# Who scales and shifts the normalised rows between the mixer and the second feed-forward: VectorE or GpSimd

## The chip, the cores and the metric

The kernel runs on one core of a Trainium2 chip: TensorE (PE in the profile), VectorE (DVE), ScalarE (ACT), GpSimd (POOL) and the queue engine SyncE (SP), with 16 DMA engines. The metric is the time of one execution on the device in microseconds (us). A time given without a unit in the text is in us; positions such as "at 1853.57" are counted from the first instruction of the profiled execution.

## What is computed

The reference is one layer of a diffusion backbone: 1024 latent and 128 context tokens of width 1024. Three sub-layers, each closed by a layer norm over `ALPHA * x + ...`:

```python
x = layer_norm(ALPHA * x + 0.5 * g1 * swiglu(x * (1.0 + sc1) + sh1, w_f1_in, w_f1_out), ln_g[0], ln_b[0])
y, aux = mixer(x * (1.0 + sc2) + sh2)
x = layer_norm(ALPHA * x + g2 * y, ln_g[1], ln_b[1])
x = layer_norm(ALPHA * x + 0.5 * g3 * swiglu(x * (1.0 + sc3) + sh3, w_f2_in, w_f2_out), ln_g[2], ln_b[2])
```

The change touches the third line's layer norm. Its result is used twice: transposed, modulated and split in two 16-bit halves as the input of the second feed-forward, and, multiplied by `ALPHA`, as the residual that the second feed-forward's output is added to. For the first use the factors `ln_g[1]`, `ln_b[1]` are folded into the modulation columns, so the tile `Y` holds only the normalised rows `(x - mean) * rstd` when it is transposed. For the second use each row must still be multiplied by `ALPHA * ln_g[1]` and shifted by `ALPHA * ln_b[1]`.

## The kernel before

**Tiles.** The 1152 tokens are nine tiles of 128 rows; `Y[:, t, :]` is tile t, 128 partitions by 1024 fp32. A chunk is three tiles (384 columns of the transposed input). Weights and inputs are split in a high and a low 16-bit part, and every product is made of three matmul passes.

**Class `MixOut`** is the hand-over from the mixer to the second feed-forward. TensorE makes the mixer's output projection (line 1591) tile by tile, in halves of 512 columns. VectorE's program is `vector`: for each tile `gated` (line 1676, out of PSUM times the gate row), `sums` (line 1683 adds the residual, 1688 and 1689 take mean and variance), `residual` (1668, 1669: the next tile's residual times and plus a row), `unit` (1696: subtract the mean, times the root). GpSimd's program is `pool`: per tile two instructions on one column, 1758 and 1759, which make the reciprocal root that `unit` waits for. When `unit` has run, TensorE transposes the tile (line 142, `turn_piece`, eight pieces per chunk), ScalarE modulates it (164) and makes the high part (169), and VectorE makes the low part: `rest_pieces`, line 183, one `tensor_tensor` of 128x384 per piece with both inputs in SBUF. ScalarE may be at most two pieces ahead of `rest_pieces`, for it has two buffers.

**The step in question** is `affine(dve, *tiles)`: for each tile one `tensor_tensor` that multiplies `Y[:, t, :]` by the row `gB` (1705) and one that adds the row `bB` (1706). Before the first of them, both rows are multiplied by `ALPHA` (line 1747). A tile may be changed only when its transposes are done (`feeds[...].turned`). VectorE's program is written out by hand, and the nine calls stand in it one by one: tile 0 in the last round of `vector`, tiles 1 to 5 among the products of the feed-forward's group 0, tiles 6 to 8 in group 1 (`rows=True`).

**The feed-forward.** Eleven groups of two blocks. TensorE's order for group 0 is six block-and-chunk units n = 0 to 5 (`OPEN_ORDER`), each 48 matmuls of line 2010; the transposes of the last chunk (tiles 6 to 8) are woven into unit n=1, and units n=3 and n=5 need that chunk's low parts, all eight pieces of `rest_pieces` (`wait_columns`). Two PSUM bank pairs alternate between the units, so a unit waits for VectorE's `product` (2367 and a maximum, 124) of the unit two before it. Then group 1: `up(1,0,0)`, the spreads of maxima (119), `up(1,0,1)`, `up(1,0,2)`, and `down(0)` (line 2055), whose 18 half tiles go through three PSUM banks; VectorE adds each to `Y` (`add`, line 2402). These adds are the first reader of the scaled rows. Groups 2 to 10 run in a loop.

**VectorE between unit n=3 and `add`** in program order: `product(n=3)`; `win_scale(2)` (2323 to 2328) and, when ScalarE has made the high part (2190), `win_lo(2)` (2334); `wout_scale(0)`: twice a 128x2048 multiply (2342) and a maximum (124), then small steps; `product(n=4)`; `wout_lo(0)` (2359 twice); `product(n=5)`; `hidden_max(0)`; two `win_max` (124); then group 1's products, scales and low parts.

Of the kernel before, what the change touches and what calls it, by code (L numbers as in the profile page):

```python
# [16 lines left out]
ALU = mybir.AluOpType  # L17
# [9 lines left out]
KT = D // P  # L27
N_LAT, N_CTX = 1024, 128
TOK = N_LAT + N_CTX
NT = TOK // P  # L30
# [3 lines left out]
TPC = CH // P  # L34
# [12 lines left out]
ALPHA = 2.0 ** 0.25  # L47
# [1487 lines left out]
class MixOut:  # L1535


    def __init__(self, K, nc, place, banks, w_at, row_at, feed_at, res_at):
        self.K, self.nc = K, nc
        sem = lambda n: K.semaphore(f"mixout_{n}")  # L1540
        fixed = lambda name, shape, at, dt=F32: nc.alloc_sbuf_tensor_at(f"mixout_{name}", shape, dt, offset=at)
        assert w_at == MIX_W_AT
        self.split = K.split
        assert feed_at == MIX_FEED_AT
        self.gR, self.bR = fixed("residual_ln_g", [P, D], row_at), fixed("residual_ln_b", [P, D], row_at + 4096)
        tmp = [fixed(f"feed_{i}", [P, CH], feed_at + 1536 * i) for i in range(4)]
        self.st, self.mv, self.rs = place("mixout_stats", [P, 2, 6]), place("mixout_meanvar", [P, NT, 2]), place("mixout_rstd", [P, NT])
        self.half = place("mixout_minus_half", [P, 1])
        self.gate = place("mixout_gate_rows", [P, 2, D])
        self.gB, self.bB = place("mixout_ln_g_rows", [P, D]), place("mixout_ln_b_rows", [P, D])  # L1550
        self.xs = [fixed(f"residual_{i}", [P, D], res_at + 4096 * i) for i in range(2)]
        self.feeds = [Feed(K, None, nc, "mixout", K.Y, tmp[0:2], banks[0:4], 7, 6, ((0, 3), (3, 6))),
                      Feed(K, None, nc, "mixout_end", K.Y, tmp[2:4], banks[4:7], 7, 6, ((6, 9),))]
        self.py = banks[4:7]
        self.rows, self.affine_rows, self.res, self.res_used = (
            sem("rows_loaded"), sem("ln_rows_loaded"), [sem("residual_even"), sem("residual_odd")], sem("residual_used"))
        self.chain, self.pchain, self.y_ready, self.y_taken = (sem(n) for n in ("chain", "pool_chain", "y_ready", "y_taken"))
        self.bn, self.rstd, self.z = sem("bn_done"), sem("rstd_done"), sem("z_done")

    def load(self, sp):  # L1560

# [134 lines left out]
        self.nc.vector.tensor_scalar(Y[:, t, :], Y[:, t, :], self.mv[:, t, 0:1], self.rs[:, t:t + 1],  # L1696
                                     ALU.subtract, ALU.mult).then_inc(self.z, 1)

    def affine(self, dve, *tiles):

        Y = self.K.Y
        for t in tiles:
            dve.wait_ge(self.feeds[t // 6].turned, KT if t // TPC != 1 else 2 * KT)
            dve.wait_ge(self.z, t + 1)
            self.link(self.nc.vector.tensor_tensor(Y[:, t, :], Y[:, t, :], self.gB[:], ALU.mult))
            self.link(self.nc.vector.tensor_tensor(Y[:, t, :], Y[:, t, :], self.bB[:], ALU.add))

    def vector(self, dve, win_max, win_scale, win_lo):

        main = self.feeds[0]  # L1710
# [10 lines left out]
        for c, t in ((0, 3), (1, 6)):  # L1721
# [19 lines left out]
            self.gated(dve, t + 2, 1)  # L1741
            self.sums(dve, t + 2)
            self.residual(dve, t + 3)
            if c == 0:
                dve.wait_ge(self.affine_rows, 32)
                for rows in (self.gB, self.bB):
                    self.link(self.nc.vector.tensor_scalar(rows[:], rows[:], ALPHA, None, ALU.mult))
            else:
                self.affine(dve, 0)
            self.unit(dve, t + 2)  # L1750

    def pool(self, gp):

        nc, link = self.nc, Chain(gp, self.pchain)
        link(nc.gpsimd.memset(self.half[:], -0.5))
        for t in range(NT):
            gp.wait_ge(self.bn, t + 1)
            link(nc.gpsimd.tensor_scalar(self.rs[:, t:t + 1], self.mv[:, t, 1:2], EPS, None, ALU.add))
            nc.gpsimd.tensor_tensor(self.rs[:, t:t + 1], self.rs[:, t:t + 1], self.half[:], ALU.pow).then_inc(self.rstd, 1)


class Ending:
# [82 lines left out]
def ffn_phase(nc, K, place, banks, tag, w_in, w_out, unit_i, first=False, out_dst=None):  # L1845

    with ExitStack() as ctx:
        sem = lambda n: K.semaphore(f"{tag}_{n}")
        Y = K.Y
# [462 lines left out]
        def _(dve):  # L2312
# [96 lines left out]
            def group(i, par, n, fresh=False, last=False, at=None, late=None, brackets=False, rows=False):  # L2409
# [11 lines left out]
                hidden_lo(i - 1, 1 - par)  # L2421
                win_lo(i * GB + 1, 1)
                product(i, par, 0, 1)
                if rows:
                    mix.affine(dve, 6, 7, 8)
                product(i, par, 0, 2)
                if not last:
                    win_scale(i * GB + 2, 0)
# [4 lines left out]
                more = at is not None and at < 7 * Modulation.STEPS  # L2433
                if not fresh:
                    dve.wait_ge(y_added, (i - 1) * HPG + 3)
                for t in range(NT):
                    add(i - 1, t, fresh)
                    if more:
                        steps(at + t, at + t + 1)
                    if brackets and t % 2 == 0 and t:  # L2440
                        dve.wait_ge(y_added, (i - 1) * HPG + t + 3)
                        qkv.bracket(dve, t // 2 - 1)
# [147 lines left out]
            else:  # L2590
# [1 line left out]
                mix.splits(dve)  # L2592
                mix.vector(dve, win_max, win_scale, win_lo)
                dve.wait_ge(end.gates, 32)
                mix.affine(dve, 1)
                product(0, 0, 0, 0, n=0)
                late.rest_pieces(dve, 0, 0, 1, 2, 3, 4, 5)
                product(0, 0, 1, 0, n=1)
                late.rest_pieces(dve, 0, 6, 7)
                win_max(2, 0, 1)  # L2600
                mix.affine(dve, 2)
                product(0, 0, 0, 1, n=2)
                mix.affine(dve, 3, 4)
                product(0, 0, 0, 2, n=3)
                win_scale(2, 0)
                win_lo(2, 0)
                wout_scale(0)
                product(0, 0, 1, 1, n=4)
                wout_lo(0)
                mix.affine(dve, 5)  # L2610
                product(0, 0, 1, 2, n=5)
                hidden_max(0)
                win_max(3, 1, 1)
# [954 lines left out]
```

## Time and profile before

| | us |
|---|---|
| median of 3 runs | 2631.96 |
| lowest and highest run | 2628.84, 2632.33 |
| the profiled execution | 2627.32 |
| its span, first to last instruction | 2625.6 |
| TensorE busy in it | 2451.6 (93%) |
| VectorE busy | 1925.7 (73%) |
| ScalarE busy | 827.6 (32%) |
| GpSimd busy | 186.5 (7%) |

The profiled execution lies 4.6 us under the median of the runs and 1.5 us under the lowest. Its span is 1.7 us shorter than its own time. The granted clock of TensorE is a mean of 0.97 of full speed. The stage that the change touches lies between about 1720 and 1910 us of the span; from 2000 to 2510 us the loop of groups runs.

### The profile page before, as it was taken

The page shows a single profiled execution, that of the slowest core. Times are in us where ns is not written, and L with a number is a line of the kernel's source. Part 1 is how long each engine was busy: PE and PEld are TensorE (multiplying, and loading weights), DVE is VectorE, ACT ScalarE, POOL GpSimd, SP SyncE. Part 2 cuts the span into 40 slices and gives each one's busy share as a digit, 9 for nine tenths or more (in the row PEclk, how much of TensorE's full clock was granted, in tenths as well). Part 3 has the DMA queues.
Part 4 walks back from the last instruction along what each step waited for, and adds up shares of the span by engine and source line. Part 5 has one row for each costly group of instructions (what it writes and reads, how often), then busy time and mean ns, then how long its engine had stood idle before and what let it go on. Part 6 is the DMA issues. An engine that isn't in the chain of part 4 may idle for free. (4 is left out here: it accounts for less than half of the span.)

```text
span 2625.6 us, 38449 instructions
## 1 busy us (share of the span) xinstructions
PE 2451.6 (93%) x15508; PEld 1500.0 (57%) x15508; DVE 1925.7 (73%) x2867; ACT 827.6 (32%) x1313; POOL 186.5 (7%) x220
## 2 busy tenths in 40 slices
PE   7999999999999787999799889899899999999987
PEld 2555555555555466777576666545455555555543
DVE  4687777789576766888648658798877676677687
ACT  2411111111121345777644454623222121122220
POOL 0000000000000022222200000311000000000002
PEclk9999999999999889999899999899999999999998
DMA  8133322331212111000120111231211111111001
GB/s 329 49 113 97 97 83 94 97 113 62 67 36 85 63 37 27 1 1 1 31 67 15 42 45 37 69 102 49 65 48 48 48 33 47 48 48 38 26 25 65
DMA packets 151085, 160.55 MB, mean 61 GB/s; under 512 B 11767, under 2 KB 128403, under 8 KB 149922
## 3 DMA queue, kind: packets, MB, share of 16 engines
q1 hardware_dynamic: 150946, 158.61, 19.1%
q8 instruction: 98, 1.61, 0.3%
q14 instruction: 41, 0.34, 0.0%
HBM read 148.47 MB, written 10.12 MB: 60 GB/s over the span
## 5 line engine op out<-in xcount | busy, mean ns | idle before, releaser
L2010 PE MATMUL psum<-act_hi,ffn_win_hi 128*128 128x384 f16 x2064 | 675.2, 327 | 4.8 <-DVE ffn_win_lo L2334 2.4
L2010 PE MATMUL psum<-act_lo,ffn_win_hi 128*128 128x384 f16 x2064 | 674.8, 327 | 0.0
L2010 PE MATMUL psum<-act_hi,ffn_win_lo 128*128 128x384 f16 x2064 | 674.7, 327 | 0.0
L2210 ACT ACTIVATE ffn_silu<-psum,ffn_win_inverse 128x384 f32<-128x384 f32 x132 | 76.3, 578 | 1061.5 <-PE psum L2010 1057.8
L2402 DVE SCALAR_TENSOR_TENSOR Y<-psum,ffn_h_unit,Y 128x512 f32<-128x512 f32 x324 | 239.8, 749 | 108.2 <-PE psum L2055 106.2
L2055 PE MATMUL psum<-ffn_wout_hi,ffn_h_hi 128*128 128x512 f16 x720 | 278.1, 386 | 7.5 <-issue 5.3
L2010 PEld LDWEIGHTS psum<-act_hi,ffn_win_hi 128*128 128x128 f16 x2064 | 202.5, 98 | 139.1 <-DVE ffn_win_lo L2334 2.8
L2010 PEld LDWEIGHTS psum<-act_hi,ffn_win_lo 128*128 128x128 f16 x2064 | 202.5, 98 | 134.7 <-issue 2.0
L2010 PEld LDWEIGHTS psum<-act_lo,ffn_win_hi 128*128 128x128 f16 x2064 | 202.5, 98 | 133.9 <-issue 1.5
L2055 PE MATMUL psum<-ffn_wout_lo,ffn_h_hi 128*128 128x512 f16 x720 | 277.7, 386 | 0.0
L2055 PE MATMUL psum<-ffn_wout_hi,ffn_h_lo 128*128 128x512 f16 x720 | 277.2, 385 | 0.0
L2367 DVE SCALAR_TENSOR_TENSOR ffn_h_even<-psum,ffn_win_inverse,ffn_silu 128x384 f32<-128x384 f32 x72 | 44.2, 614 | 123.5 <-ACT ffn_silu L2210 123.3
L2055 PEld LDWEIGHTS psum<-ffn_wout_hi,ffn_h_hi 128*128 128x128 f16 x720 | 71.7, 100 | 97.3 <-issue 10.9
L2906 PE MATMUL psum<-act_hi,scan_w_hi 128*128 128x384 f16 x384 | 125.4, 326 | 0.0
L2906 PE MATMUL psum<-act_lo,scan_w_hi 128*128 128x384 f16 x384 | 125.2, 326 | 0.0
L2906 PE MATMUL psum<-act_hi,scan_w_lo 128*128 128x384 f16 x384 | 125.2, 326 | 0.0
L2190 ACT ACTIVATE ffn_win_hi<-ffn_win_raw,ffn_win_scale 128x2048 f16<-128x2048 f32 x44 | 87.7, 1994 | 115.9 <-DVE ffn_win_inverse L2328 90.0
L429 DVE SCALAR_TENSOR_TENSOR mod_sums<-w_mod,silu_cond,mod_sums 128x1024 f32<-128x1024 f32 x98 | 122.8, 1277 | 0.0
L2055 PEld LDWEIGHTS psum<-ffn_wout_hi,ffn_h_lo 128*128 128x128 f16 x720 | 71.5, 99 | 88.1 <-issue 5.7
L1343 DVE TENSOR_REDUCE score_min<-psum 128x1 f32<-128x1280 f32 (+1 forms) x72 | 97.5, 1354 | 33.1 <-PE psum L1136 22.2
L1355 DVE TENSOR_TENSOR probsT_lo<-psum,probsT_hi 128x512 fp32r<-128x512 f32 x162 | 105.5, 683 | 19.7 <-ACT probsT_hi L1274 19.5
L2055 PEld LDWEIGHTS psum<-ffn_wout_lo,ffn_h_hi 128*128 128x128 f16 x720 | 71.6, 99 | 83.3 <-issue 4.6
(379 smaller groups left out, 4298.3 us busy)
## 6 DMA issues: line engine op xcount, KB each, us to landing
ffn_win_raw<-in_w_in SPq DMA_DIRECT2D x88, 512.0 KB, 5.1
w_mod<-in_w_mod SPq DMA_DIRECT2D x36, 1024.0 KB, 5.0
ffn_wout_raw<-in_w_out SPq DMA_DIRECT2D x44, 512.0 KB, 4.1
scan_w_raw<-in_w_mix SPq DMA_DIRECT2D x20, 512.0 KB, 5.3
x_after<-Y SPq DMA_DIRECT2D x9, 512.0 KB, 2.6
mixout_residual<-x_after SPq DMA_DIRECT2D x9, 512.0 KB, 3.5
Y<-in_x_sample SPq DMA_DIRECT2D x8, 512.0 KB, 11.6
ffn_residual<-in_x_sample SPq DMA_DIRECT2D x8, 512.0 KB, 3.3
```

The source lines that it names most:

```text
L429: ins = nc.vector.scalar_tensor_tensor(acc, w, factor, acc, ALU.mult, ALU.add)
L1343: self.nc.vector.tensor_reduce(self.low[:, u % 2, s:s + 1], self.score_view(u, s), AX_X, ALU.min).then_inc(self.s_min, 1)
L1355: nc.vector.tensor_tensor(self.pt[g % self.NPT][1][:], self.T[i % 2], self.pt[g % self.NPT][0][:].bitcast(F32), ALU.subtract).then_inc(sel ...
L2010: last = nc.tensor.matmul(bank[:, 0:CH], win[b][w][:, half, k, :], K.A[a][:, k, c * CH:(c + 1) * CH], start=(n == 0), stop=(n == 3 * KT - 1))
L2055: last = nc.tensor.matmul(py[m % 3], h[a][:, b, t * P:(t + 1) * P], wout[w][:, b, 0 if mod else int(t == CTX_T), half * 512:(half + 1) * 512],
L2190: nc.scalar.activation(win[par][0][:], wraw[par][:], ACT.Copy, scale=ws[:, par:par + 1]).then_inc(in_hi, 1)
L2210: nc.scalar.activation(sa[s][:], pa[s][:, 0:CH], ACT.Silu, scale=winv[:, b:b + 1]).then_inc(silu, 1)
L2367: nc.vector.scalar_tensor_tensor(dst, pu[s][:, 0:CH], winv[:, b:b + 1], sa[s][:], ALU.mult, ALU.mult).then_inc(hprod, 1)
L2402: ins = nc.vector.scalar_tensor_tensor(dst, py[m % 3], hq[:], dst, ALU.mult, ALU.add)
L2906: last = nc.tensor.matmul(proj[u % 2][:, 0:CH], w[x][:, k, :], K.A[y][:, k, i * CH:(i + 1) * CH], start=(m == 0), stop=(m == 3 * KT - 1))
```

## The change

`affine` and its nine calls leave VectorE's program, and so does the scaling of the two rows. GpSimd does both in `MixOut.pool`: the two rows behind the root of tile 0, and then, in a second loop behind all nine roots, the multiply and the add of each tile in the order 0 to 8, with the same waits as before (`turned`, `z`). The add of each tile counts a new semaphore `affined`. VectorE waits for all nine of them once, ahead of the first `add` in group 1. Nothing else moves: no DMA, no buffer, no order of TensorE or ScalarE.

```diff
@@ MixOut
-    def affine(self, dve, *tiles):
-        Y = self.K.Y
-        for t in tiles:
-            dve.wait_ge(self.feeds[t // 6].turned, KT if t // TPC != 1 else 2 * KT)
-            dve.wait_ge(self.z, t + 1)
-            self.link(self.nc.vector.tensor_tensor(Y[:, t, :], Y[:, t, :], self.gB[:], ALU.mult))
-            self.link(self.nc.vector.tensor_tensor(Y[:, t, :], Y[:, t, :], self.bB[:], ALU.add))
@@ vector
-            if c == 0:
-                dve.wait_ge(self.affine_rows, 32)
-                for rows in (self.gB, self.bB):
-                    self.link(self.nc.vector.tensor_scalar(rows[:], rows[:], ALPHA, None, ALU.mult))
-            else:
-                self.affine(dve, 0)
             self.unit(dve, t + 2)
@@ pool
             nc.gpsimd.tensor_tensor(self.rs[:, t:t + 1], self.rs[:, t:t + 1], self.half[:], ALU.pow).then_inc(self.rstd, 1)
+            if t == 0:
+                gp.wait_ge(self.affine_rows, 32)
+                for rows in (self.gB, self.bB):
+                    link(nc.gpsimd.tensor_scalar(rows[:], rows[:], ALPHA, None, ALU.mult))
+        Y = self.K.Y
+        for t in range(NT):
+            gp.wait_ge(self.feeds[t // 6].turned, KT if t // TPC != 1 else 2 * KT)
+            gp.wait_ge(self.z, t + 1)
+            link(nc.gpsimd.tensor_tensor(Y[:, t, :], Y[:, t, :], self.gB[:], ALU.mult))
+            nc.gpsimd.tensor_tensor(Y[:, t, :], Y[:, t, :], self.bB[:], ALU.add).then_inc(self.affined, 1)
@@ group (VectorE)
                 product(i, par, 0, 1)
-                if rows:
-                    mix.affine(dve, 6, 7, 8)
                 product(i, par, 0, 2)
...
+                if rows:
+                    dve.wait_ge(mix.affined, NT)
                 for t in range(NT):
                     add(i - 1, t, fresh)
@@ VectorE's program of group 0: the calls of affine for tiles 1, 2, 3 and 4, and 5 go
```

## Rows read from the trace of the kernel before

**Rows 1.** The page, busy time by engine: busy us, share, instructions
```profile
PE 2451.6 (93%) x15508; PEld 1500.0 (57%) x15508; DVE 1925.7 (73%) x2867; ACT 827.6 (32%) x1313; POOL 186.5 (7%) x220
```

**Rows 2.** By stretch: its length, busy us of PE, PEld, DVE, ACT, POOL; granted clock
```profile
1716.00:1851.00 135.00, 134.93 (x726) 72.65 (x726) 116.59 (x147) 37.41 (x64) 21.01 (x19) 0.99 0.20 59
1851.00:1890.00 39.00, 32.13 (x171) 17.70 (x170) 35.95 (x53) 12.00 (x14) 0.00 (x0) 0.91 0.26 81
1960.00:2510.00 550.00, 549.75 (x3112) 305.05 (x3110) 390.98 (x511) 108.14 (x119) 0.00 (x0) 1.00 0.14 42
```

**Rows 3.** TensorE's waits from 1716 to 2510: total us, times, longest
```profile
PE psum L2010 <- DVE ffn_h_even L2367: 2.4, 1, 2.4
PE psum L2055 <- DVE Y L2402: 1.8, 1, 1.8
PE psum L119 <- DVE ffn_win_row_max L124: 1.6, 1, 1.6
PE psum L119 <- DVE ffn_h_top L2375: 1.0, 1, 1.0
```

**Rows 4.** TensorE's timeline behind the first of these waits: start, duration, instruction
```profile
1854.18 0.52 PE L2010 MATMUL psum<-act_hi,ffn_win_lo 128*128 128x384 f16 x1
...
1856.93 0.33 PE L2010 MATMUL psum<-act_hi,ffn_win_lo 128*128 128x384 f16 x1
```

**Rows 5.** Groups of VectorE by line: busy us, mean ns of one
```profile
L1705 DVE TENSOR_TENSOR Y<-Y,mixout_ln_g_rows 128x1024 f32<-128x1024 f32 x9 | 10.9, 1217 | 0.2
L1747 DVE TENSOR_SCALAR mixout_ln_g_rows<-mixout_ln_g_rows 128x1024 f32<-128x1024 f32 x1 | 0.7, 696 | 0.0
```

**Rows 6.** VectorE's timeline from 1808 to 1853
```profile
1808.19 0.81 DVE L1696 TENSOR_SCALAR Y<-Y,mixout_meanvar,mixout_rstd 128x1024 f32<-128x1024 f32 x1 [0.56 <-POOL mixout_rstd L1759]
...
1836.08 0.62 DVE L2367 SCALAR_TENSOR_TENSOR ffn_h_even<-psum,ffn_win_inverse,ffn_silu 128x384 f32<-128x384 f32 x1 [0.86 <-ACT ffn_silu L2210]
...
1840.87 2.35 DVE L2334 SCALAR_TENSOR_TENSOR ffn_win_lo<-ffn_win_raw,ffn_win_scale,ffn_win_hi 128x2048 f16<-128x2048 f32 x1 [2.49 <-ACT ffn_win_hi L2190]
...
1852.91 0.60 DVE L2367 SCALAR_TENSOR_TENSOR ffn_h_even<-psum,ffn_win_inverse,ffn_silu 128x384 f32<-128x384 f32 x1
```

**Rows 7.** GpSimd's lines 876 and 289: ns min/median/max; mean ns in the second
```profile
L876 POOL TENSOR_TENSOR q_twice<-q_rope_a,q_rope_b x7: 2436/2442/2449, 1051.6 to 1249.1; 128x1024 f32<-128x1024 f32 x7
...
L289 POOL MEMSET mod_row_base<- 128x1024 f32 x1 | 1.0, 951 | 0.0
```

**Rows 8.** GpSimd behind VectorE: line 1758, and one of them in both timelines
```profile
L1758 POOL TENSOR_SCALAR mixout_rstd<-mixout_meanvar x9: 412/1080/2207, 1719.7 to 1805.4; 128x1 f32<-128x1 f32 x9
...
1748.07 2.21 POOL L1758 TENSOR_SCALAR mixout_rstd<-mixout_meanvar 128x1 f32<-128x1 f32 x1 [6.41 <-DVE mixout_meanvar L1689]
...
1747.90 2.30 DVE L2334 SCALAR_TENSOR_TENSOR ffn_win_lo<-ffn_win_raw,ffn_win_scale,ffn_win_hi 128x2048 f16<-128x2048 f32 x1
```

**Rows 9.** VectorE behind GpSimd: both timelines near 1672, and line 3341's ns
```profile
1671.73 8.41 POOL L1494 TENSOR_TENSOR mixout_w_lo<-mixout_w_raw,mixout_w_hi 128x1024 f16<-128x1024 f32 x4 [25.63 <-ACT mixout_w_hi L1477]
...
1673.10 0.84 DVE L3341 TENSOR_SCALAR states<-states,chunk_sums 128x128 f32<-128x128 f32 x1
...
1674.75 1.22 DVE L3376 TENSOR_SCALAR param_cols<-param_cols 128x8 f32<-128x8 f32 x1
...
L3341 DVE TENSOR_SCALAR states<-states,chunk_sums x8: 286/286/837, 1398.0 to 1673.1; 128x128 f32<-128x128 f32 x8
```

**Rows 10.** Both timelines near 970
```profile
969.60 1.75 POOL L998 TENSOR_TENSOR q_square_sums<-q_square_sums,minus_half 128x8 f32<-128x8 f32 x1
...
969.89 0.75 DVE L839 TENSOR_TENSOR k_rope_a<-qk_rows,k_rope_tables 128x192 f32<-128x192 f32 x2
```

**Rows 11.** VectorE's timeline: the sixth piece of the last chunk, and the last two
```profile
1818.90 0.56 DVE L183 TENSOR_TENSOR act_lo<-mixout_feed,act_hi 128x384 f16<-128x384 f32 x1 [0.80 <-ACT act_hi L169]
...
1823.32 1.03 DVE L183 TENSOR_TENSOR act_lo<-mixout_feed,act_hi 128x384 f16<-128x384 f32 x2
```

**Rows 12.** The chain of work that ended last, from 1890: start, us, what
```profile
1889.95 19.60 PE psum L2055 x90
```

More of the change, by code:

```diff
@@ L1557, in __init__ @@
         self.chain, self.pchain, self.y_ready, self.y_taken = (sem(n) for n in ("chain", "pool_chain", "y_ready", "y_taken"))
-        self.bn, self.rstd, self.z = sem("bn_done"), sem("rstd_done"), sem("z_done")
+        self.bn, self.rstd, self.z, self.affined = sem("bn_done"), sem("rstd_done"), sem("z_done"), sem("rows_affine")
     def load(self, sp):
@@ L2594, in _ @@
                 dve.wait_ge(end.gates, 32)
-                mix.affine(dve, 1)
                 product(0, 0, 0, 0, n=0)
@@ L2600, in _ @@
                 win_max(2, 0, 1)
-                mix.affine(dve, 2)
                 product(0, 0, 0, 1, n=2)
-                mix.affine(dve, 3, 4)
                 product(0, 0, 0, 2, n=3)
@@ L2609, in _ @@
                 wout_lo(0)
-                mix.affine(dve, 5)
                 product(0, 0, 1, 2, n=5)
```

## The prediction, made before the change was run

> **What bounds the kernel now.** I read the page first: TensorE is busy for 93% of the span, GpSimd for 7% [rows 1]. A mean says nothing about the stage that is edited, so next the busy time by stretch. From 1716 to 1851 TensorE works without a break (134.93 of 135), although VectorE is also busy for 116.6; from 1851 to 1890 it works 32.1 of 39; from 1960 to 2510 it again has no break (549.75 of 550) [rows 2]. So a shift of TensorE at 1890 is carried to 2510 unchanged, and behind 2510 it meets the same last group, only later or earlier. What the change is worth is decided by when TensorE gets through 1851 to 1890.
>
> The list of waits gives the four holes in that stretch, all caused by VectorE [rows 3]: 2.4 at 1853 (`up(1,0,0)` needs `product(n=4)`), 1.0 and 1.6 (the spreads of maxima), 1.8 (the third half tile of `down(0)` needs the first `add`); 6.9 together. Behind a hole the matmuls of line 2010 last 0.52 instead of 0.33 for a while [rows 4]: the granted clock is at the lower of its two levels, and ten matmuls that start 0.32 apart instead of 0.16 cost 1.6. This happens twice before 1890, so 3.2. Hence the most that freeing VectorE could give here is about 10.
>
> **What leaves VectorE.** Nine tiles at two instructions of 1.22 (line 1705; 1706 is alike), 22 in all, and two of 0.70 [rows 5]. Only what stands behind 1851, or feeds the four holes, counts. `affine(5)` stands ahead of `product(n=5)`: 2.45 that close the holes of 1.0 and 1.6 nearly (0.3 stays) and the slow clock behind them. `affine(6,7,8)` stands ahead of the first `add`: 7.4 that close the hole of 1.8. The hole of 2.4 stays: `product(n=4)` hangs on unit n=3 (VectorE waited 0.86 for it at 1836 and 2.49 for ScalarE at 1840 [rows 6]), then on `win_lo` and `wout_scale`, with no `affine` in between. So with GpSimd's work free of any effect TensorE comes through 1 + 1.3 + 1.8 + 1.6 = 5.7 earlier by the holes; a replay of the stretch, instruction by instruction, gives 6.6. That is the gain before side effects.
>
> **What GpSimd takes on.** Eighteen passes over 128x1024 fp32. The nearest row is line 876, the same operation, shape and types: 2.44 [rows 7]; the lower bound is line 1494 with one 16-bit input, 8.41 for four, 2.10 each [rows 9]. I take 2.44: 44 in all, from about 1807 (the ninth root; without `affine(0)` `unit(8)` runs about 1.8 earlier than at 1808.19 [rows 6]) to 1851 undisturbed. The added wait stands ahead of the first `add`, near 1890, with the adds and all of group 1's rest queued behind it; it would bind only if a pass cost over 4.4. It costs nothing.
>
> **What the passes do to VectorE.** This is the unknown cost. The trace shows the two engines excluding each other. GpSimd's line 1758, one column wide, takes 0.41 at best and 2.21 when VectorE is in a 128x2048 instruction with two SBUF inputs, and ends 0.08 behind it [rows 8]. The other way, two VectorE instructions met the four passes of line 1494: line 3341, 0.29 otherwise, took 0.84, and a 128x8 one took 1.22, and they ended at 1673.94 and 1675.97, where the first and the second pass end (1671.73 plus 2.10 and 4.20) [rows 9]. So one that wants what a pass holds waits for that pass's end, and is let in before the next pass. These two have one tensor input; no row has an instruction with two SBUF inputs behind a long pass. But such instructions hold GpSimd up, so they take the same thing, and I take it that they are held up in turn. The bounds for one such instruction are 0 and a whole pass.
>
> The Trainium skill (SBUF — State Buffer, section "SBUF: two separate sides") says it outright: the pair of ports that VectorE and GpSimd share is an exclusive lock, taken by VectorE also for an instruction with two SBUF inputs against a GpSimd one that reads SBUF, and the loser waits for the whole instruction. By that rule the sum is the forecast below, without it the first rival. In one point the trace differs: near 970 VectorE's two-input instructions ran at their usual pace inside a 1.75 root over 128x8 [rows 10], so it is the streaming that locks, not the whole instruction; a pass streams throughout.
>
> **The replay with waits.** I lay the passes (2.44, of which about 0.15 is issue) beside VectorE's program from 1807. The eight pieces of `rest_pieces` (0.5 each, two SBUF inputs) now come every 1.36 at ScalarE's pace (0.56 of work, 0.80 of idle) and the last ends at 1824.35 [rows 11]. In future each waits for the pass that runs, and the next pass waits for it: one per 2.3 + 0.5 = 2.8. Piece 0 ends at 1812.5, piece 5 at 1826.5; ScalarE's eighth piece needs piece 5, its activation for `product(n=1)` comes behind, so that product ends at 1829.8; pieces 6 and 7 end at 1831.8 and 1834.6. TensorE reaches unit n=3 at 1828.2 (0.6 lost on a transpose that waits for ScalarE) and waits 6.4 there, with 1.6 of slow clock behind it. Unit n=3 ends at 1844.1 instead of 1835.2. `product(n=3)`, `win_scale` and ScalarE's high part bring `win_lo` to 1849.5 (0.2 of wait); the first 128x2048 multiply waits a whole pass, 2.3; then `wout_scale` runs clear, the last pass having ended at 1858.7; `product(n=4)` ends at 1864.6 instead of 1853.5. TensorE, done with unit n=5 at 1859.9, waits 4.7 plus 1.6 of clock. From there on the gain from above is real: no wait for the spreads but 0.3, none at `down(0)`, which starts at 1890.7 and takes 23.3 for 18 half tiles of 1.295: 1914.0. Before, `down(0)` ended at 1889.95 + 19.60 = 1909.55 [rows 12]. That is +4.45; the same replay made for the kernel before comes out 0.35 early, so +4.8. By holes alone: 0.6 + 6.4 + 4.7 + 0.3 = 12.0 against 6.9, the same clock loss: +5.1.
>
> **The two rows behind root 0.** They end somewhere between 0.95 each (a memset of that shape, which reads nothing) and 2.44 (a pass) [rows 7]; one input is nearer to the first, I take 1.1. Together they hold VectorE's steps of tiles 0 and 1 up by 0 to about 2. TensorE has no hole from 1716 to 1851 [rows 2], so VectorE is ahead of it there, by a margin that no row tells; most of the delay should vanish in it, and I charge 0.3. The 1.4 that VectorE saves later [rows 5] has no hole to close.
>
> **Sum.** +4.8 + 0.3 = +5.1: the profiled execution's 2627.3 becomes 2632.4, and the median of 2631.96 becomes 2637.0. Bounds of the forecast itself: passes of 2.13 give TensorE's end at 1911.0, +2; GpSimd getting in ahead of `unit(8)`, and a whole pass more at two later places, gives 1917.6, +8.4, and +10 with the dear rows.
>
> The Trainium skill (GPSIMD Engine Reference, section 3.1) has 4497 ns for such an add over 2048 columns; half of it, an estimate, is 2.25 for 1024, and the sum by it would be +3.9. Line 876 decides.
>
> **Rivals.** (1) Two-input instructions of VectorE are not held by a pass; only those with one input are. For: [rows 10], and that both held ones have one input. Against: the other direction [rows 8]. Place: the pieces of `rest_pieces` and the first multiply of `wout_scale`. Price: the 6.4, 2.3 and their clock vanish, TensorE ends `down(0)` at 1902.9, -6.6: 2625.4. It decides from the point at which the pieces wait under about 0.9 each, for then they stay in ScalarE's shadow. (2) They are held but for part of a pass, or two pieces slip in between passes: half way between -6.6 and +5.1 lies -0.8, give or take 2: 2631. (3) VectorE isn't let in between linked passes: pieces wait until 1851, unit n=3 starts near 1862 instead of 1827, +31: 2663. Against: both held instructions got in at the next pass end [rows 9]. (4) GpSimd gets behind and the new wait binds; it needs 4.4 per pass.
>
> **Chances.** Forecast 0.70 (2634 to 2642), rival 1 0.11, rival 2 0.13, rival 3 0.04, rival 4 0.02. A measurement of this kernel tells about 0.2%, 5.3, from no change. The forecast lies on that line: 0.42 of its 0.70 above, 0.28 below. Slower 0.48 (with 3 and 4), same 0.41 (with rival 2), faster 0.11. Range 2629 to 2642: it leaves out rival 1, rival 3 and the dearest tail, together under 0.2.
>
> **What would show it.** Right: line 183 on the last chunk at 2.3 to 2.8 a piece, ended at a pass's end; a wait of TensorE of about 6 at unit n=3 for `act_lo` L183, and one of 4 to 6 for `product(n=4)`; none for the first `add`; 18 passes of 2.4 to 2.8 that end near 1859. Wrong: pieces at 0.55, or passes much shorter than 2.1, or the new wait in VectorE's list.

## The result, and the profile after

Over 20 runs of each kernel the median went from 2631.01 to 2634.53 us: a ratio of 1.0017, with a 95% interval of 1.0011 to 1.0023, which is 2.9 to 6.1 us more. That lies inside the range given (2629 to 2642) and just under the line of 0.2% that was drawn between "same" and "slower"; the single number, 2637.0, asked for 5.1 more, the medians show 3.5. The chances leaned a little to "slower" (0.48) over "same" (0.41), and it came out on the other side of that line; but the whole interval lies above 1, so these runs do show the kernel slower. Of the later runs, one of e2 (5129.24) and one of before (3389.98) took far longer than all others: the ratios leave them out, the medians given count them. The profiled execution of after has a span of 2632.4; that of before 2625.6.

The page of after, its span and the busy time by engine (busy us, share, instructions), beside [rows 1]:

```profile
span 2632.4 us, 38448 instructions
PE 2452.1 (93%) x15508; PEld 1499.4 (57%) x15508; DVE 1922.7 (73%) x2847; ACT 829.1 (31%) x1313; POOL 234.7 (9%) x240
```

GpSimd has 48.2 us more to do. VectorE lost eighteen instructions of 1.22 and two of 0.70, 23.4 in all, and yet is busy for only 3.0 less: the rest is time in which its instructions were longer than before.

By stretch, moved 2.3 us against [rows 2] for the reason below (length, busy us of PE, PEld, DVE, ACT, POOL; granted clock):

```profile
1718.30:1853.30 135.00, 127.72 (x665) 67.30 (x666) 112.58 (x130) 37.16 (x63) 68.26 (x38) 0.96 0.16 51
1853.30:1892.30 39.00, 35.45 (x210) 20.96 (x209) 33.32 (x40) 11.32 (x14) 0.71 (x2) 0.96 0.32 99
1962.00:2512.00 550.00, 549.00 (x3103) 304.06 (x3101) 389.20 (x515) 108.34 (x119) 0.00 (x0) 1.00 0.14 43
```

The stretch that had no hole, the first, now has 7.3 us of them (TensorE busy for 127.72 instead of 134.93), and the stretch that had 6.9 has 3.6. Together that is 10.8 of holes instead of 6.9, 3.9 more, which is most of the change. TensorE's waits of that time say who causes them (total us, times, longest; compare [rows 3]):

```profile
PE psum L2005 <- DVE act_lo L183: 5.2, 1, 5.2
PE psum L2005 <- DVE ffn_h_even L2362: 2.9, 1, 2.9
...
PE psum L142 <- ACT mixout_feed L164: 1.6, 2, 1.1
...
PE psum L119 <- DVE ffn_win_row_max L124: 0.6, 1, 0.6
PE psum L119 <- DVE ffn_win_inverse L2323: 0.5, 1, 0.5
```

(VectorE's lines behind `affine` stand five lower than before: L2005 is `up`, L2362 `product`, L2397 `add`, L2050 `down`.) The hole of 1.8 for the first `add` is gone, and of the two for the spreads 0.6 is left. In their place stand 5.2 for the last low piece of the last chunk, at unit n=3, and 1.6 for two transposes; the one for `product(n=4)` grew from 2.4 to 2.9. The 0.5 for `win_inverse` lies elsewhere, at 1746, ahead of the passes: it comes from the two rows (e1 below).

GpSimd's timeline (start, us, instruction): the two rows, the first three passes and the last one.

```profile
1724.61 2.80 POOL L1748 TENSOR_SCALAR mixout_ln_g_rows<-mixout_ln_g_rows 128x1024 f32<-128x1024 f32 x1
1727.49 3.09 POOL L1748 TENSOR_SCALAR mixout_ln_b_rows<-mixout_ln_b_rows 128x1024 f32<-128x1024 f32 x1
...
1808.91 2.35 POOL L1753 TENSOR_TENSOR Y<-Y,mixout_ln_g_rows 128x1024 f32<-128x1024 f32 x1
1811.35 2.69 POOL L1754 TENSOR_TENSOR Y<-Y,mixout_ln_b_rows 128x1024 f32<-128x1024 f32 x1
1813.99 2.35 POOL L1753 TENSOR_TENSOR Y<-Y,mixout_ln_g_rows 128x1024 f32<-128x1024 f32 x1
...
1851.61 2.36 POOL L1754 TENSOR_TENSOR Y<-Y,mixout_ln_b_rows 128x1024 f32<-128x1024 f32 x1
```

VectorE's timeline of the same time (in brackets the idle time before an instruction and what ended it):

```profile
1726.43 1.53 DVE L1696 TENSOR_SCALAR Y<-Y,mixout_meanvar,mixout_rstd 128x1024 f32<-128x1024 f32 x1
...
1809.06 2.76 DVE L1696 TENSOR_SCALAR Y<-Y,mixout_meanvar,mixout_rstd 128x1024 f32<-128x1024 f32 x1 [1.07 <-POOL mixout_rstd L1744]
...
1814.12 15.78 DVE L183 TENSOR_TENSOR act_lo<-mixout_feed,act_hi 128x384 f16<-128x384 f32 x6 [0.16 <-ACT act_hi L169]
...
1833.21 4.35 DVE L183 TENSOR_TENSOR act_lo<-mixout_feed,act_hi 128x384 f16<-128x384 f32 x2
1837.48 2.27 DVE L124 TENSOR_REDUCE ffn_win_row_max<-ffn_win_raw 128x1 f32<-128x2048 f32 x1
...
1850.56 0.99 DVE L2323 TENSOR_TENSOR ffn_win_inverse<-ffn_win_unit,act_units 128x1 f32<-128x1 f32 x1
1853.69 2.43 DVE L2329 SCALAR_TENSOR_TENSOR ffn_win_lo<-ffn_win_raw,ffn_win_scale,ffn_win_hi 128x2048 f16<-128x2048 f32 x1 [2.14 <-ACT ffn_win_hi L2185]
1856.04 2.28 DVE L2337 TENSOR_TENSOR ffn_wout_gated<-ffn_wout_raw,ffn_gate_rows 128x2048 f32<-128x2048 f32 x1
...
1865.81 0.60 DVE L2362 SCALAR_TENSOR_TENSOR ffn_h_even<-psum,ffn_win_inverse,ffn_silu 128x384 f32<-128x384 f32 x1
...
1895.77 2.07 DVE L2397 SCALAR_TENSOR_TENSOR Y<-psum,ffn_h_unit,Y 128x512 f32<-128x512 f32 x3
```

Six pieces in 15.78, so one every 2.63: the spacing of the passes and not the 0.56 of the piece [rows 11]. The last piece ends at 1837.56, and with it the hole at n=3. The first `add`, at 1895.77, waits for no GpSimd: the new wait costs nothing.

**How the experiments are read.** The profiles of two kernels differ ahead of the edited stage too: the first `gated` (line 1676) starts at 1715.18 before and at 1717.47 after, though all that lies ahead is the same. So the table counts from there. "Stage" is from that start to the start of the last of `down(0)`'s 108 matmuls; "rest" is from there to the end of the span.

| kernel | first `gated` | last matmul of `down(0)` | stage | against before | rest |
|---|---|---|---|---|---|
| before | 1715.18 | 1909.17 | 193.98 | | 716.43 |
| after | 1717.47 | 1915.86 | 198.39 | +4.41 | 716.49 |
| e1_rows_on_vectore | 1718.15 | 1916.13 | 197.98 | +4.00 | 718.12 |
| e2_no_passes | 1715.15 | 1903.00 | 187.85 | -6.13 | 718.70 |
| e3_one_input | 1721.23 | 1911.71 | 190.48 | -3.50 | 718.49 |
| e4_behind_pieces | 1717.65 | 1920.02 | 202.37 | +8.39 | 717.18 |
| e5_in_the_adds | 1717.97 | 1905.74 | 187.77 | -6.21 | 718.51 |
| e6_unit_first | 1716.66 | 1916.13 | 199.47 | +5.49 | 717.20 |
| e7_behind_product4 | 1715.42 | 1921.66 | 206.24 | +12.26 | 716.48 |

After against before: +4.41 in the stage, +0.06 in the rest, together 4.5, inside the interval of the timed runs. Each row is one profile. Where no pass runs, the count agrees to 0.1: the first matmul behind the hole for `product(n=4)` starts 138.39 (before), 138.45 (e2) and 138.37 (e5) behind the first `gated`.

### The profile page after: what moved, and what is told of

It is laid out like the page before. It is cut to its first block and busy times, and to the rows that moved or that the text cites. A ratio compares the mean times of both kernels' runs of the same rounds, so it can differ in the third digit from the quotient of the medians.

```text
span 2632.4 us, 38448 instructions
## 1 busy us (share of the span) xinstructions
PE 2452.1 (93%) x15508; PEld 1499.4 (57%) x15508; DVE 1922.7 (73%) x2847; ACT 829.1 (31%) x1313; POOL 234.7 (9%) x240
## 5 line engine op out<-in xcount | busy, mean ns | idle before, releaser
L2005 PE MATMUL psum<-act_hi,ffn_win_hi 128*128 128x384 f16 x2064 | 675.2, 327 | 10.5 <-DVE act_lo L183 5.2
L2005 PE MATMUL psum<-act_lo,ffn_win_hi 128*128 128x384 f16 x2064 | 675.0, 327 | 0.0
L2005 PE MATMUL psum<-act_hi,ffn_win_lo 128*128 128x384 f16 x2064 | 674.9, 327 | 0.0
L2397 DVE SCALAR_TENSOR_TENSOR Y<-psum,ffn_h_unit,Y 128x512 f32<-128x512 f32 x324 | 239.9, 749 | 109.3 <-PE psum L2050 107.4
L2005 PEld LDWEIGHTS psum<-act_hi,ffn_win_hi 128*128 128x128 f16 x2064 | 202.5, 98 | 145.3 <-DVE act_lo L183 5.6
L2050 PE MATMUL psum<-ffn_wout_hi,ffn_h_hi 128*128 128x512 f16 x720 | 278.5, 387 | 6.4 <-issue 5.4
L2005 PEld LDWEIGHTS psum<-act_hi,ffn_win_lo 128*128 128x128 f16 x2064 | 202.5, 98 | 134.7 <-issue 2.0
L2005 PEld LDWEIGHTS psum<-act_lo,ffn_win_hi 128*128 128x128 f16 x2064 | 202.5, 98 | 134.0 <-issue 1.7
L2050 PE MATMUL psum<-ffn_wout_lo,ffn_h_hi 128*128 128x512 f16 x720 | 278.2, 386 | 0.0
L2050 PE MATMUL psum<-ffn_wout_hi,ffn_h_lo 128*128 128x512 f16 x720 | 277.6, 386 | 0.0
L2362 DVE SCALAR_TENSOR_TENSOR ffn_h_even<-psum,ffn_win_inverse,ffn_silu 128x384 f32<-128x384 f32 x72 | 44.2, 614 | 131.3 <-ACT ffn_silu L2205 131.2
L2050 PEld LDWEIGHTS psum<-ffn_wout_hi,ffn_h_hi 128*128 128x128 f16 x720 | 71.6, 99 | 96.5 <-issue 11.6
L2050 PEld LDWEIGHTS psum<-ffn_wout_hi,ffn_h_lo 128*128 128x128 f16 x720 | 71.5, 99 | 88.4 <-issue 6.0
L2050 PEld LDWEIGHTS psum<-ffn_wout_lo,ffn_h_hi 128*128 128x128 f16 x720 | 71.6, 99 | 83.5 <-issue 5.1
```

The source lines that it names most:

```text
L2005: last = nc.tensor.matmul(bank[:, 0:CH], win[b][w][:, half, k, :], K.A[a][:, k, c * CH:(c + 1) * CH], start=(n == 0), stop=(n == 3 * KT - 1))
L2050: last = nc.tensor.matmul(py[m % 3], h[a][:, b, t * P:(t + 1) * P], wout[w][:, b, 0 if mod else int(t == CTX_T), half * 512:(half + 1) * 512],
L2362: nc.vector.scalar_tensor_tensor(dst, pu[s][:, 0:CH], winv[:, b:b + 1], sa[s][:], ALU.mult, ALU.mult).then_inc(hprod, 1)
L2397: ins = nc.vector.scalar_tensor_tensor(dst, py[m % 3], hq[:], dst, ALU.mult, ALU.add)
```

## The experiments

**e2: no passes at all.** What is the gain worth, if GpSimd's work has no side effect? The eighteen passes and the wait for them are left out (so the residual is neither scaled nor shifted); the rows are still scaled on GpSimd.

```
-        Y = self.K.Y
-        for t in range(NT):
-            gp.wait_ge(self.feeds[t // 6].turned, KT if t // TPC != 1 else 2 * KT)
-            gp.wait_ge(self.z, t + 1)
-            link(nc.gpsimd.tensor_tensor(Y[:, t, :], Y[:, t, :], self.gB[:], ALU.mult))
-            nc.gpsimd.tensor_tensor(Y[:, t, :], Y[:, t, :], self.bB[:], ALU.add).then_inc(self.affined, 1)
...
-                if rows:
-                    dve.wait_ge(mix.affined, NT)
```

> The changed kernel without the eighteen passes and without the wait for them: the scaling and shifting of the residual rows is left out, everything else is as in the changed kernel. It measures what VectorE's freed time is worth with nothing in return. My theory (the changed kernel's loss is the passes holding VectorE up): pieces of line 183 on the last chunk at 0.55 again, no wait of TensorE at unit n=3, the wait for product(n=4) 2.4 as before, none for the maximum of h, 0.3 for the weights' maximum, none at down(0); TensorE ends down(0) 6.6 earlier than in the kernel before, less what the two row scalings cost; time about 6 below before. Rival (the loss comes from the moved row scalings or from the chance of the run): the time stays at or above that of before.

Measured: 2627.17 against 2630.91, a ratio of 0.9987 (0.9978 to 0.9996). Stage -6.13. TensorE's waits:

```profile
PE psum L1999 <- DVE ffn_h_even L2356: 2.0, 1, 2.0
PE psum L119 <- DVE ffn_win_row_max L124: 1.6, 1, 1.6
PE psum L119 <- DVE ffn_win_inverse L2317: 0.5, 1, 0.5
```

So taking the work off VectorE is worth about what the replay gave, 6.6, and the passes alone turn -6.13 into +4.41: 10.5 us of side effect. The rest of the span came out 2.27 longer, of which more below.

One wait missed the expectation: the one for the weights' maximum is 1.6 and not 0.3. The clock is behind it. Five us from the end of the hole for `product(n=4)`, in before, in e2 and in e5 (columns as in [rows 2]):

```profile
1853.60:1858.60 5.00, 5.00 (x22) 2.56 (x23) 3.94 (x3) 3.79 (x3) 0.00 (x0) 0.68 0.00 0
1853.60:1858.60 5.00, 5.00 (x31) 3.04 (x32) 3.93 (x3) 3.83 (x3) 0.00 (x0) 1.00 0.01 2
1856.40:1861.40 5.00, 5.00 (x22) 2.56 (x23) 3.93 (x3) 3.77 (x3) 0.00 (x0) 0.69 0.00 0
```

In e2 the granted clock stayed at the upper level there (1.00), so TensorE came to the spread earlier and waited longer: 1.6, where e5 waits 0.4. Either way VectorE sets the time of that spread, 148.61 behind the first `gated` in e2 and 148.53 in e5, so the gain is the same. Why the clock didn't fall in e2 stays open.

**e4: the passes behind the pieces.** One line more on GpSimd: no pass before all of the last chunk's low pieces are done.

```
         Y = self.K.Y
+        gp.wait_ge(self.feeds[1].lo, KT)
         for t in range(NT):
```

> The changed kernel with one wait more: GpSimd begins its passes when the last chunk's eight pieces are done. My theory: the pieces are 0.55 again and the wait at unit n=3 goes; instead the passes now run from about 1824 to beyond 1870 and hold the two 128x2048 multiplies, the small steps of wout_scale and wout_lo up by up to 2.1 each; product(n=4) is some 4 late, TensorE's wait for it about 6; the end within 2 of the kernel before, so 2 to 4 below the changed kernel. Rival (the pieces are the only thing that a pass disturbs): the whole gain of about 6 against before.

Measured: 2638.37, a ratio of 1.0034 (1.0022 to 1.0046); stage +8.39. This is slower than after, not back near before, and the expectation was wrong. The pieces are at 0.56 again and the hole at n=3 is gone, but the passes now lie over what comes next. TensorE's longest wait:

```profile
PE psum L2006 <- DVE ffn_h_even L2363: 10.1, 1, 10.1
```

VectorE's timeline ahead of that product and behind it:

```profile
1841.08 2.02 DVE L2324 TENSOR_TENSOR ffn_win_inverse<-ffn_win_unit,act_units 128x1 f32<-128x1 f32 x1
...
1847.60 4.44 DVE L2338 TENSOR_TENSOR ffn_wout_gated<-ffn_wout_raw,ffn_gate_rows 128x2048 f32<-128x2048 f32 x1
...
1854.39 4.30 DVE L2338 TENSOR_TENSOR ffn_wout_gated<-ffn_wout_raw,ffn_gate_rows 128x2048 f32<-128x2048 f32 x1
...
1861.05 2.17 DVE L2342 TENSOR_SCALAR ffn_wout_unit<-ffn_wout_max 128x2 int32<-128x2 int32 x1
...
1865.78 8.66 DVE L2355 SCALAR_TENSOR_TENSOR ffn_wout_lo<-ffn_wout_gated,ffn_wout_scale,ffn_wout_hi 128x2048 f16<-128x2048 f32 x2 [1.07 <-ACT ffn_wout_hi L2191]
```

And on GpSimd's timeline, the pass that waited for the second half of `wout_lo`:

```profile
1872.26 4.39 POOL L1754 TENSOR_TENSOR Y<-Y,mixout_ln_g_rows 128x1024 f32<-128x1024 f32 x1
```

Each 128x2048 multiply takes 4.4 or 4.3 instead of 2.28, so each was held for about 2.1, which is what is left of a pass; and a pass behind such an instruction takes 4.39 instead of 2.35. Two small steps were held as long: `win_inverse` (2.02 instead of 0.16) and a 128x2 `tensor_scalar` (2.17 instead of 0.17). The four together are 8.0, and the hole for `product(n=4)`, 2.0 in e2, grew by as much, to 10.1. The cost didn't go with the pieces; it went to the next instructions with two inputs in SBUF, and to one step with a single input.

**e7: the passes behind `product(n=4)`.** To see whether that holds for any place, the passes were started later still, and each tile's adds made to wait for that tile alone.

```
         Y = self.K.Y
+        gp.wait_ge(hprod, 7)
         for t in range(NT):
...
                 for t in range(NT):
+                    if rows:
+                        dve.wait_ge(mix.affined, t + 1)
                     add(i - 1, t, fresh)
```

> The changed kernel, but GpSimd starts its passes only when product(n=4) is done, and each tile's adds wait for that tile alone. All four holes in front are then those of a stretch without passes. Theory (any VectorE instruction with two SBUF inputs is held for what is left of a pass, not the pieces of rest_pieces alone): the two wout_lo take about 4.4 each instead of 2.3, and the six pieces of hidden_lo come every 2.65 instead of 0.55, so that hidden_lo lasts about 15 instead of 3.3 and everything behind it, the adds too, comes about 12 to 16 later; a wait of TensorE of 8 to 15 in down(0), and its last matmul starts 4 to 13 later than in the kernel before (194.0): about 202. The adds, with one input in PSUM, keep 0.75. Rival (the cost of the passes lay in the chain of rest_pieces alone, a chain that runs through ScalarE's two buffers): hidden_lo stays near 3.3, and the end comes 4 to 6 earlier than before, near 188, as where no pass ran.

Measured: one run of 2639.86 beside 2627.51; stage +12.26, at the upper end of the 4 to 13 that the theory gave (its single value, 202, was 4.2 too early: the last matmul came 206.2 behind the first `gated`), and far from the rival's -4 to -6. TensorE's longest wait:

```profile
PE psum L2051 <- DVE Y L2398: 11.0, 1, 11.0
```

VectorE's timeline: `hidden_lo`, and an add beside a pass:

```profile
1874.45 15.91 DVE L2387 SCALAR_TENSOR_TENSOR ffn_h_lo<-ffn_h_even,ffn_h_factor,ffn_h_hi 128x384 f16<-128x384 f32 x6
...
1902.97 0.75 DVE L2398 SCALAR_TENSOR_TENSOR Y<-psum,ffn_h_unit,Y 128x512 f32<-128x512 f32 x1 [1.52 <-PE psum L2051]
```

`hidden_lo` takes 15.91 where after has 3.26: again 2.65 a piece, in a step that has nothing to do with the buffers of `rest_pieces`. So the chain of `rest_pieces` isn't special; VectorE's instructions with both inputs in SBUF were held here too, where the passes ran. The adds, with one input in PSUM, keep their 0.75 of before. One detail was off: the two `wout_lo` took 7.30 together, not 8.8; the first of them came when a pass was two thirds through.

**e3: passes with one input.** Is it the length of a GpSimd instruction that holds VectorE, or what it reads? Each pass multiplies `Y` by 1.0 with a `tensor_scalar`, one input instead of two (so the residual is again neither scaled nor shifted); the add is changed in the same way.

```
-            link(nc.gpsimd.tensor_tensor(Y[:, t, :], Y[:, t, :], self.gB[:], ALU.mult))
+            link(nc.gpsimd.tensor_scalar(Y[:, t, :], Y[:, t, :], 1.0, None, ALU.mult))
```

> The changed kernel with each of the eighteen passes made a tensor_scalar (times 1.0) over the same tile: the multiplication by and addition of the rows are left out. It asks whether a GpSimd pass with one SBUF input holds VectorE's two-input instructions too. In the changed kernel a VectorE tensor_tensor ran at 1.23 while the second row scaling was in progress. Theory A (any streaming GpSimd pass holds the ports): pieces of line 183 wait as before, 2.6 or more apiece, passes of 2.7. Theory B (only a pass with two inputs holds them, or a one-input pass holds them for part of its time): pieces at 0.55 to 1.4, no wait at unit n=3.

Measured (one run, 2631.92): stage -3.50, and no hole at n=3; one hole grew:

```profile
PE psum L2005 <- DVE ffn_h_even L2362: 4.3, 1, 4.3
```
A pass on GpSimd's timeline:

```profile
1815.77 2.78 POOL L1754 TENSOR_SCALAR Y<-Y 128x1024 f32<-128x1024 f32 x1
```

On VectorE's, one of the pieces that took longest, and the first multiply of `wout_scale`:

```profile
1821.98 0.85 DVE L183 TENSOR_TENSOR act_lo<-mixout_feed,act_hi 128x384 f16<-128x384 f32 x1 [0.80 <-ACT act_hi L169]
...
1849.88 3.12 DVE L2337 TENSOR_TENSOR ffn_wout_gated<-ffn_wout_raw,ffn_gate_rows 128x2048 f32<-128x2048 f32 x1
```

These passes are longer, 2.78 against 2.35, and hold VectorE far less: a piece takes 0.56 to 0.87, the multiply 0.83 more than its 2.29. So length is not what holds: a `tensor_tensor` pass with two inputs holds for nearly all of its time, a `tensor_scalar` pass with one input for a part. (The instruction and its number of inputs were changed together; which of the two decides is not separated.) Nor are these passes free: the hole for `product(n=4)` is 4.3 where e2 has 2.0, and the stage gains 3.50 instead of 6.13. With pieces under 0.9 the chain stays in ScalarE's shadow, which is the condition that the first rival named.

**e1: the rows on VectorE again.** What do the two row scalings cost?

```
+            if c == 0:
+                dve.wait_ge(self.affine_rows, 32)
+                for rows in (self.gB, self.bB):
+                    self.link(self.nc.vector.tensor_scalar(rows[:], rows[:], ALPHA, None, ALU.mult))
             self.unit(dve, t + 2)
```

(and the same lines out of `pool`)

> The changed kernel, but the two rows are scaled by VectorE again, where the kernel before had it; only the eighteen passes stay on GpSimd. Theory (the rows cost little, the passes cost the rest): VectorE's unit of tile 0 comes back from 1.53 to 0.81, the two scalings cost VectorE 0.70 each, the hole of 0.5 ahead of the spread of maxima that waits for win_inverse is gone, and the last matmul of down(0) starts 0.3 to 1 earlier, counted from the first gated, than in the changed kernel (198.4): about 197.8. The waits of 5.2 at unit n=3 and 2.9 at product(n=4) stay. Rival (the 2.8 and 3.1 us scalings are what holds the stage): the end comes back by 2 or more, and one of the two large waits shrinks.

Measured: stage 0.41 shorter than after. The hole of 0.5 for `win_inverse` is gone; the wait of 5.2 at n=3 stays, and that for `product(n=4)` is 2.7. In after the two take 2.80 and 3.09 and hold `unit` of tile 0 for 0.72 (1.53 instead of 0.81); of that 0.5 comes through as the hole for `win_inverse`, so VectorE's lead hides only some 0.2. (The one run of its time, 2635.97, can't show 0.4.)

**e6: `unit(8)` ahead of the first pass.** In after the first pass started 0.15 ahead of `unit(8)`, which then took 2.76. The prediction had laid it the other way round. One wait gives that order:

```
         Y = self.K.Y
+        gp.wait_ge(self.z, NT)
         for t in range(NT):
```

> The changed kernel with one more wait on GpSimd: no pass starts before VectorE's unit of tile 8 has ended. Theory (a pass holds the whole of any VectorE instruction with the two ports in use that starts inside it, and the first pass caught unit(8) that way, 2.76 instead of 0.81): unit(8) takes 0.81 again, the first transpose wait of TensorE shrinks from 1.6 to about 0.4, and the first pass starts 0.8 later. The pieces then start about 1.9 earlier against a row of passes that ends about 1 later, so the wait at unit n=3 shrinks from 5.2 to about 3.5 while product(n=4) may have to wait longer; end of down(0) 1 to 3 earlier than 198.4. Rival (unit(8) was late for another cause): unit(8) stays above 2 and nothing moves.

Measured: one run of 2635.05 beside 2627.51; stage +5.49, 1.08 later than after and not 1 to 3 earlier. TensorE's two large waits:

```profile
PE psum L2006 <- DVE ffn_h_even L2363: 5.9, 1, 5.9
PE psum L2006 <- DVE act_lo L183: 5.1, 1, 5.1
```

VectorE's timeline, `unit(8)`, `win_inverse` and the first multiply of `wout_scale`:

```profile
1808.24 0.81 DVE L1696 TENSOR_SCALAR Y<-Y,mixout_meanvar,mixout_rstd 128x1024 f32<-128x1024 f32 x1 [1.07 <-POOL mixout_rstd L1744]
...
1847.23 1.90 DVE L2324 TENSOR_TENSOR ffn_win_inverse<-ffn_win_unit,act_units 128x1 f32<-128x1 f32 x1
...
1853.53 4.44 DVE L2338 TENSOR_TENSOR ffn_wout_gated<-ffn_wout_raw,ffn_gate_rows 128x2048 f32<-128x2048 f32 x1
```

`unit(8)` is at 0.81 again, and the last piece ends 1.7 earlier in the stage (1835.01 less 1716.66 is 118.35; in after 120.1). But TensorE also reaches n=3 earlier, so the hole keeps its 5.1, and the passes now end at 1855.82, just late enough for `win_lo` to hold up the last pass and for that pass to hold the first multiply: 4.44. `win_inverse` takes 1.90, where after has 0.99. The hole at `product(n=4)` grows to 5.9, 3.0 more than in after: 2.15 by the multiply, 0.9 by `win_inverse`. What was saved at one place was paid at the next.

**e5: passes where VectorE reads PSUM.** If only instructions with two SBUF inputs are held, the place for passes is beside the adds. Built from before: the rows and tiles 0 to 4 stay on VectorE, and tiles 5 to 8 go to GpSimd, behind the first add.

```
+        Y = self.K.Y
+        gp.wait_ge(y_added, 4)
+        for t in range(5, NT):
+            gp.wait_ge(self.feeds[t // 6].turned, KT if t // TPC != 1 else 2 * KT)
+            gp.wait_ge(self.z, t + 1)
+            link(nc.gpsimd.tensor_tensor(Y[:, t, :], Y[:, t, :], self.gB[:], ALU.mult))
+            nc.gpsimd.tensor_tensor(Y[:, t, :], Y[:, t, :], self.bB[:], ALU.add).then_inc(self.affined, 1)
...
-                if rows:
-                    mix.affine(dve, 6, 7, 8)
...
                 for t in range(NT):
+                    if rows and t >= 5:
+                        dve.wait_ge(mix.affined, t - 4)
                     add(i - 1, t, fresh)
...
-                mix.affine(dve, 5)
```

> From the kernel before: the scaling of the two rows and tiles 0 to 4 stay on VectorE; tiles 5 to 8 go to GpSimd, but behind the first add of down(0), and VectorE waits per tile ahead of that tile's adds. In this stretch VectorE's instructions read PSUM and one SBUF input. My theory (only instructions with two SBUF inputs, or one input in the fast mode, are held): the eight passes last 2.35 each, the adds keep 0.75, nothing of VectorE is held; the holes of 1.0, 1.6 and 1.8 close to 0.3 and the gain of about 6.6 is kept: time about 6 below before, 0.2 to 0.3%. Rival (any GpSimd pass slows VectorE, or the passes come too late for the adds of tiles 5 to 8): adds of 1.5 and more, or waits of VectorE for GpSimd, and no gain.

Measured: 2625.66 against 2630.91, a ratio of 0.9981 (0.9972 to 0.9990), faster than both kernels. Stage -6.21, as much as with no passes at all. TensorE's waits for the two steps ahead of `down(0)`:

```profile
PE psum L2017 <- DVE ffn_h_even L2374: 2.4, 1, 2.4
PE psum L119 <- DVE ffn_win_row_max L124: 0.4, 1, 0.4
```

VectorE's timeline, the last two adds:

```profile
1905.52 1.41 DVE L2409 SCALAR_TENSOR_TENSOR Y<-psum,ffn_h_unit,Y 128x512 f32<-128x512 f32 x2 [1.21 <-POOL Y L1766]
```

The thirteen adds between the first three and these two, all beside passes, keep 0.75, and the passes keep 2.35. Only the last tile is waited for, 1.21 of VectorE's time, which opens no hole in TensorE. The four tiles that matter, those ahead of `product(n=5)` and of the adds, leave VectorE; the five that cost nothing there stay.

**What the rest of the span does.** In e2, e3 and e5 the rest is 2.1 to 2.3 longer than in before, in after and e7 it isn't. The difference lies in the last group. Two stretches of it, 609.0 to 613.2 and 622.7 to 629.6 us after the last matmul of `down(0)`, in before (columns as in [rows 2]):

```profile
2518.17:2522.37 4.20, 3.15 (x10) 1.46 (x11) 4.17 (x3) 0.00 (x0) 0.00 (x0) 0.60 0.00 0
2531.87:2538.77 6.90, 5.35 (x25) 2.49 (x26) 5.83 (x15) 1.12 (x2) 0.00 (x0) 1.00 0.00 0
```

The same two in e5:

```profile
2514.74:2518.94 4.20, 3.14 (x20) 1.92 (x21) 4.17 (x3) 0.00 (x0) 0.00 (x0) 1.00 0.00 0
2528.44:2535.34 6.90, 6.13 (x15) 2.49 (x16) 5.03 (x14) 1.12 (x2) 0.00 (x0) 0.51 0.00 0
```

Both kernels have a hole of 2.4 for `win_lo` there and then one for a spread. In before the granted clock is low (0.60) behind the first, and VectorE sets the time of the spread anyway: that hole is 1.3. In e5 the clock is full there (1.00), the hole is 2.85, and the low clock (0.51) follows behind it, where nothing covers it. It doesn't go with the time won in the stage: e1, with a stage of 198.0, has a rest of 718.1, and after, with 198.4, has 716.5. Why the clock falls behind the one hole in some profiles and behind the other in others stays open, and so does whether it does so in every run of a kernel.

## Why the prediction was right, step by step

| step | predicted | measured |
|---|---|---|
| gain without side effects | -6.6 | -6.13 with the rows on GpSimd (e2); rows 0.41 (e1), so -6.5; -6.21 with four tiles moved (e5) |
| one undisturbed pass | 2.44 | 2.35 |
| one piece of `rest_pieces` | every 2.8 | every 2.63 |
| last piece ends, from the first `gated` | 1834.6 - 1715.18 = 119.4 | 120.1 |
| holes: transpose, n=3, `product(n=4)`, spreads | 0.6, 6.4, 4.7, 0.3 | 1.6, 5.2, 2.9, 0.6 |
| `product(n=4)` ends, from the first `gated` | 1864.6 - 1715.18 = 149.4 | 1866.41 - 1717.47 = 148.9 |
| two rows on GpSimd | 1.1 each, cost 0.3 | 2.80 and 3.09, cost 0.41 |
| new wait | 0 | 0 |
| end of `down(0)` | +5.1 | +4.41 |

**The mechanism** was right: in these traces VectorE's instructions with two SBUF inputs wait for the running pass, are let in before the next, and so take the pace of the passes. This was the unknown cost; nothing in before showed it directly, and it was inferred from the other direction [rows 8] and from two short held instructions [rows 9]. e4 and e7 show it at three other places (2.1 for a 128x2048 multiply, 2.65 a piece in `hidden_lo`). The 0.15 of a pass in which the replay let VectorE in already shows in e4: the first multiply ends at 1852.04, less its usual 2.29 that is 1849.75, 0.14 ahead of the end of the pass (1845.47 + 4.42 = 1849.89). Rivals 1 and 2 fall with the 2.63, rival 1 once more with e7; rival 3 with the same row, since pieces got in at every pass end; rival 4 with the first `add`. One reading of the prediction doesn't stand: that streaming is what locks. The passes of e3 go over the same 128x1024 tiles and held a piece for 0.3 at most. Why the root of [rows 10] held nothing stays open.

The Trainium skill (SBUF — State Buffer, section "SBUF: two separate sides") says that VectorE with two SBUF inputs and a GpSimd instruction that reads SBUF take the shared ports for the whole instruction, and lists two-port performance modes beside the two inputs. With passes of two inputs the traces agree (2.63, 4.44, 2.65). They differ in e3: that GpSimd instruction reads SBUF too, runs 2.78, and held a piece for 0.3 at most and the multiply for 0.83. There the measurement decides.

**Where sizes were off.** Three steps of the replay missed, and they nearly cancelled.
- `unit(8)` was laid ahead of the first pass. In after the pass came first, by 0.15, and held it for 1.95. That made the transpose hole 1.6 instead of 0.6 and the pieces 0.7 later; the hole at n=3 came out at 5.2, since TensorE came there later too.
- A held piece was charged to the passes at its full 0.5. The passes beside which a VectorE instruction got in take 2.54 to 2.69, so 0.2 to 0.3 more than 2.35. Eighteen passes then last 45.06 (1808.91 to 1853.97) and not 51.7. So they were over when the first 128x2048 multiply came, at 1856.04, and the 2.3 charged there was not paid: 2.28 is its usual time.
- `win_inverse`, 128x1, was charged nothing and took 0.99, and the low clock lay over more of unit n=3. These two and the late pieces brought `win_lo` 1.7 later (from the first `gated`: 136.2 against 1849.7 - 1715.18 = 134.5), against the 2.3 saved.

So it is partly luck that +4.41 lies so near +5.1.

e6 is the test of this account. With `unit(8)` first, as the prediction had it, the multiply is held (4.44); the holes are 0.3, 5.1 and 5.9, 11.3 together against the 12.0 of the prediction's sum, and with the 0.5 of the rows the stage is +5.49 against +5.1. Here too two terms differ and offset each other: the hole at n=3 is 5.1 and not 6.4, and 1.7 of the 5.9 comes from `win_inverse`, which was charged nothing. The prediction's upper bound, +8.4, had GpSimd ahead of `unit(8)` in it as a loss; after has that order, and its stage is 1.08 shorter than that of e6.

**The two rows** were the one term outside its bounds: 1.1 was taken, 2.44 was the upper end, and they took 2.80 and 3.09. The step that failed was to reason from the number of inputs: e3's eighteen `tensor_scalar` passes show that on GpSimd this instruction costs 2.78 even with nothing beside it, more than a `tensor_tensor` with two inputs. That the cost came out near 0.3 is luck: the prediction let VectorE's lead swallow most of a delay of up to 2; the delay was 0.72, and 0.5 of it reached TensorE. The Trainium skill (GPSIMD Engine Reference, section 4.1) calls one-input work on GpSimd roughly line-rate; here it took four times VectorE's 0.70 [rows 5], and the measurement decides.

**What was wrong without showing.** The first part said that a shift at 1890 is carried to 2510 unchanged and meets the same last group there. For after the rest kept its length (0.06 more). For the faster kernels it didn't: 2.1 to 2.3 of the 6.2 were given back in the last group, through the place of the low clock.

## What to carry to other kernels

Moving elementwise work from VectorE to an idle GpSimd isn't free for VectorE: list, for the time in which the GpSimd instructions will run, every VectorE instruction with two inputs in SBUF on the path, and charge each the rest of one GpSimd instruction where that has two inputs too (passes with one input cost less, but not nothing: 2.6 of the stage in e3). Put such passes beside VectorE work that reads PSUM or only reduces, and move only those tiles that stand in the way of a wait. A shift of the passes alone isn't a cure: at three other starting points (e4, e6, e7) the cost came back in the next instructions of that kind.

## What the runs showed of the hardware beyond that

- A GpSimd `tensor_tensor` over 128x1024 fp32 in place took 2.35; a `tensor_scalar` over the same, with one input, 2.76 to 2.81 where nothing held it.
- Held by two-input passes: VectorE's `tensor_tensor` and `scalar_tensor_tensor` with both tensors in SBUF, down to 128x1 (0.99 instead of 0.16); and `tensor_scalar` with one tensor, over 128x1024 (2.76 instead of 0.81) and once over 128x2 (2.17 instead of 0.17, e4). Those over 128x1 kept 0.15 beside passes; what decides for one tensor stays open. Not held: a `tensor_reduce` over 128x2048 (2.27 in the midst of passes) and instructions with one input in PSUM (`add` 0.75, `product` 0.60 to 0.62).
- A VectorE instruction let in between two passes costs the passes 0.2 to 0.3 where it is a 128x384 one, and about 2.0 where it is 128x2048 (4.39 for the pass behind it).
